# Rotation products taken from PSUM by VectorE, the first x tiles loaded into the residual buffer, three turned tiles, weights laid out by the host, and a new order table

### What is the reference?

```python
# x (16, 2048, 1024) f32; per sequence:
xn = rms_norm(x, ln1_w)
nq, nkc, nvc, nks, nvs, nkw, nvw, ngate, rq, rk, rv, rg = split(xn @ w_in)
q  = rope(rms_norm(nq, q_norm_w), pos)              # 8 heads of 64
kc, ks, kw = (rope(rms_norm(k, k_norm_w[i]), pos) for i, k in enumerate((nkc, nks, nkw)))
o_nsa = g0 * compressed_attention + g1 * selected_attention + g2 * window_attention
rq, rk = rope(rq, pos), rope(rk, pos) * 64 ** -0.5   # 4 retention heads
o_ret = silu(rg) * group_norm(chunkwise_retention(rq, rk, rv))
h = x + concat(o_nsa, o_ret) @ w_out
y = h + square(relu(rms_norm(h, ln2_w) @ w_up)) @ w_down

def rope(x, pos):          # x1, x2: the two halves of a head
    return concat(x1 * cos - x2 * sin, x2 * cos + x1 * sin)
```

### What was edited?

- ScalarE makes a bf16 tile only for the projection `kc` now. For the ten others VectorE reads the PSUM bank itself, two products from each bank, with the weight of the norm in the same instruction where there is one; the bank is free when VectorE has read it. ScalarE's squares stay.
- `turned` is three half tiles in turn, each with a semaphore of its own; a half is moved when it is there.
- In the first chunk the four tiles of x are loaded straight into `xh`, all four at the start, and used for the norm and the residual sum; `xr` serves from the second chunk on.
- The host lays the f32 weights out as tiles, so that each partition's 4096 numbers are contiguous in memory.
- `COURSE` and `PATIENCE` have other numbers, and the order of the steps within the projections is another. Some small tiles share memory (`rstd` is `ss`, one `hs`, `vcmpT` lies in `chot`).

```diff
 def proj_steps(m):
...
+         ("rn", m, "kc"), ("kvg", m, 0), ("rot", m, "kc"), ("proj", m, 1), ("proj", m, 2), ("kvg", m, 1), ("rn", m, "k"),
+         ("kvg", m, 2), ("rot", m, "k"), ("kvg", m, 3),
...
-PATIENCE = (19.8, 15.6, 46.3, 44.2, 6.9, 20.4, 17.2, 47.6)
+PATIENCE = (21.4, 49.4, 27.1, 36.1, 18.0, 24.5, 5.2, 2569.2)
 COURSE = {
     "a": (
-        (-0.010, 0.100, 0.200, 0.300, 0.275), (0.000, 0.250, 0.418, 0.765, 1.015),
+        (0.085, 0.186, 0.309, 0.434, 0.322), (-0.396, 0.198, 0.360, 0.708, 0.902),
...
-        qnb = [sb(f"qnb{i}", [128, CH], BF16) for i in range(3)]
+        qnb = sb("qnb", [128, CH], BF16)
-        turned = sb("turned", [128, 2, CH], BF16)
+        turned = [sb(f"turned{i}", [128, CH], BF16) for i in range(3)]
...
 # ScalarE, step proj
-                        act.activation(qnb[j % 3], bank[b], AF.Copy, scale=qkw[:, c:c + 1]).then_inc(*up("act_rope"))
-                    else:
-                        act.activation(qnb[j % 3], bank[b], AF.Copy).then_inc(*up("act_rope"))
-                    evac[b] = tok["qn", n, j] = at("act_rope")
+                        if j == 0:
+                            act.activation(qnb, bank[b], AF.Copy, scale=qkw[:, c:c + 1]).then_inc(*up("act_rope"))
+                            evac[b] = tok["qn", n] = at("act_rope")
...
 # VectorE
+                elif kind == "proj" and st[2] >= 1:
+                    dve.wait_ge(*ready)
+                    if name in WCOL:
+                        dve.wait_ge(*tok["sq", n, j])
+                    dve.wait_ge(*tok["turn_last",])
+                    def by(out, table):
+                        if name in WCOL:
+                            c = WCOL[name]
+                            return dve.scalar_tensor_tensor(out, bank[b], qkw[:, c:c + 1], table, ALU.mult, ALU.mult)
+                        return dve.tensor_tensor(out, bank[b], table, ALU.mult)
+                    if j % 2:
+                        by(ru, cos)
+                        by(rv2, sin).then_inc(*up("dve_rope"))
+                        evac[b] = at("dve_rope")
+                    else:
+                        by(rw, sin).then_inc(*up("dve_rope"))
...
+                            dve.tensor_tensor(ru, ru, rw, ALU.subtract).then_inc(*up("dve_rope"))
+                        by(rw, cos).then_inc(*up("dve_rope"))
+                        evac[b] = at("dve_rope")
...
+                            dve.tensor_tensor(rv2, rv2, rw, ALU.add).then_inc(*up("dve_rope"))
                 elif kind == "rot":
-                    dve.tensor_tensor(ru, first, cos, ALU.mult)
-                    dve.tensor_tensor(rv2, first, sin, ALU.mult).then_inc(*up("dve_rope"))
-                    dve.tensor_tensor(rw, second, sin, ALU.mult).then_inc(*up("dve_rope"))
...
+                        for half, out, r in ((0, ta, ru), (1, tb, rv2)):
+                            if ("moved", (halves + half) % 3) in tok:
+                                dve.wait_ge(*tok["moved", (halves + half) % 3])
...
+                                dve.tensor_tensor(out, r, rs[i], ALU.mult).then_inc(*up("dve_rope"))
...
 # GpSimd, first load of a weight
-                elif kind in ("A", "C", "R", "E", "F"):
-                    pool.dma_start(w8, cols(w_in_d, c0, c0 + 512)).then_inc(*up(name, 16))
...
+                    pool.dma_start(slot, wt_d[cache_row[kind] - 1]).then_inc(*up(name, 16))
 # SyncE
-                    for u in range(2):
-                        sp.dma_start(xr[u], x_d[0, r0:r0 + 128, :]).then_inc(*up(f"xr_in{u}", 16))
+                    for t in range(4):
+                        sp.dma_start(xh[:, t, :], x_d[0, t * 128:t * 128 + 128, :]).then_inc(*up(f"xh_in{t}", 16))
...
```

More of the change, by code:

```diff
@@ L349, in step @@
         elif kind == "ln":
-            if st[2] == "x":
+            if st[2] == "x" and n == 0:
+                ready = 5.0 + 1.5 * st[3]
+            elif st[2] == "x":
                 self.put(self.x, "xuse", n, st[3])
@@ L358, in step @@
             self.put(self.run("dve", 0.8, self.get("sd", *st[1:])), "rows", *st[1:])
-            if st[2] == "x":
+            if st[2] == "x" and n >= 1:
                 self.put(self.now["dve"] + 5.0, "xr", self.get("xuse", n, st[3]) + 2)
@@ L375, in step @@
             if TASKS[j] in WCOL:
-                self.put(self.run("act", 0.62, done), "sq", n, j)
-            done = self.run("act", 0.66, done, self.get("qn_read", j % 3))
+                done = self.run("act", 0.62, done)
+                self.put(done, "sq", n, j)
+            if j == 0:
+                done = self.run("act", 0.66, done, self.get("qn_read"))
+                self.put(done, "qn", n)
+            else:
+                done = self.run("dve", 1.4 if j % 2 else 2.1, done)
             self.put(done, *b)
-            self.put(done, "qn", n, j)
         elif kind == "vc":
@@ L396, in step @@
         elif kind == "rot" and st[2] == "kc":
-            b, done = self.dense(0.22, self.get("qn", n, 0))
-            self.run("dve", 0.72, self.get("qn", n, 0))
+            b, done = self.dense(0.22, self.get("qn", n))
+            self.run("dve", 0.72, self.get("qn", n))
             done = self.run("dve", 0.72, done)
             self.put(done, *b)
-            self.put(done, "qn_read", 0)
+            self.put(done, "qn_read")
             self.put(self.run("dve", 3.3, self.get("rs", n, "kc")), "roped", n, "kc")
         elif kind == "rot":
-            ja, jb = PAIRS[st[2]]
-            self.put(self.run("dve", 1.4, self.get("qn", n, ja)), "qn_read", ja % 3)
-            self.put(self.run("dve", 2.1, self.get("qn", n, jb)), "qn_read", jb % 3)
             ready = self.get("rs", n, st[2]) if st[2][0] != "r" else 0.0
-            self.put(self.run("dve", 0.8 if st[2] == "rk" else 2.1, ready), "turned", n, st[2])
+            self.put(self.run("dve", 1.4, ready), "turned", n, st[2])
         elif kind == "mv":
@@ L527, in step @@
                 b, done = self.dense(1.71, self.get("feat", n, "m", t), self.get("w", (f"O{nh}", n)))
-                done = self.run("dve", 0.72, done, self.get("xr", self.x))
+                done = self.run("dve", 0.72, done, self.get("xr", self.x) if n >= 1 else 0.0)
                 self.put(done, *b)
             self.put(done, "res", n, t)
-            self.put(done + 5.0, "xr", self.x + 2)
-            self.x += 1
+            if n >= 1:
+                self.put(done + 5.0, "xr", self.x + 2)
+                self.x += 1
         elif kind == "up":
@@ L634, in emit @@
             norms.append(st)
-        if st[0] == "ln" and st[2] == "x":
+        if st[0] == "ln" and st[2] == "x" and st[1] >= 1:
             xuses.append(("lnr",) + st[1:])
-        if st[0] == "wout":
+        if st[0] == "wout" and st[1] >= 1:
             xuses.append(st)
@@ L647, in open_ @@
             return False
-        if (st[0] == "wout" or st[0] == "ln" and st[2] == "x") and len(xuses) >= 2 and xuses[-2] not in past:
+        if st[0] == "ln" and st[3] == 0 and norms[-1][3] < 3:
+            return False
+        if (st[0] == "wout" or st[0] == "ln" and st[2] == "x") and st[1] >= 1 and len(xuses) >= 2 and xuses[-2] not in past:
             return False
@@ L686, in build @@
     x_d = din("x", [NB, S, D])
[L687 to L692, removed]
+    wb_d = din("w_b", [128, 2240])
+    wt_d = din("w_tiles", [25, 128, 4096])
     wk2_d = din("cmp_wk2", [256, 64])
@@ L789, in build @@
         hx = [sb(f"hx{i}", [128, 2, 64], F32) for i in range(2)]
-        hs = [sb(f"hs{i}", [128, 2, 64], F32) for i in range(2)]
+        hs = sb("hs", [128, 2, 64], F32)
         HT = [sb(f"HT{i}", [128, 2, 64], BF16) for i in range(2)]
@@ L871, in build @@
         xuse = [st[1:] if st[0] == "ln" else st[1:2] + ("r",) + st[2:]
-                for st in plan if (st[0] == "ln" and st[2] == "x") or st[0] == "wout"]
+                for st in plan if ((st[0] == "ln" and st[2] == "x") or st[0] == "wout") and st[1] >= 1]
         xnum = {u: i for i, u in enumerate(xuse)}
@@ L879, in order @@
                 use = st[1:] if st[0] == "lnr" and st[2] == "x" else (st[1], "r", st[2]) if st[0] == "wout" else None
-                if use is not None and xnum[use] + 2 < len(xuse):
+                if st[0] == "init":
+                    yield ("xl", 0)
+                    yield ("xl", 1)
+                if use is not None and use[0] >= 1 and xnum[use] + 2 < len(xuse):
                     yield ("xl", xnum[use] + 2)
@@ L951, in pe_program @@
                     b = ring("F")
-                    pe.wait_ge(*tok["qn", n, 0])
+                    pe.wait_ge(*tok["qn", n])
                     pe.wait_ge(*evac[b])
-                    pe.matmul(bank[b], rt, qnb[0], start=True, stop=True,
+                    pe.matmul(bank[b], rt, qnb, start=True, stop=True,
                               skip_group_check=True).then_inc(*up("pe_rope"))
@@ L1040, in pe_program @@
                         pe.wait_ge(*tok["kcmp", n])
-                        pe.wait_ge(*tok["roped", n, "k"])
```

(149 more changed lines are left out.)

127 lines of the change are left out of this document (35 added, 92 removed), and 54 rows, old and new, of the table COURSE.

### What did one profiled run look like?

How to read it: one execution, slowest core, us unless ns; L and a number is a source line. 1 busy time by engine, 2 the same in 40 slices (tenths; PEclk the granted TensorE clock), 3 DMA queues, 4 the chain that set the end, 5 groups by cost and what they waited for, 6 DMA issues and landing times.

```text
span 2032.4 us, 44654 instructions; the slowest of 8 cores (2010.2 to 2032.4 us)
## 1 busy us (share of the span) xinstructions
PE 1820.1 (90%) x13696; PEld 973.8 (48%) x13696; DVE 1081.1 (53%) x2585; ACT 1006.7 (50%) x2065; POOL 445.9 (22%) x423
## 2 busy tenths in 40 slices
PE   3557778998999999999999999999999999999799
PEld 2234334544554555545544455454554455554344
DVE  5457545674765366564647657464556526432222
ACT  3346443646572667547553455445474456553211
POOL 3120051142011320213211420223111230222122
PEclk9778889999999999999999999999999999999899
DMA  9976988779544345424454455333444334233442
GB/s 155 166 165 121 184 180 209 184 185 237 195 149 136 116 157 204 131 91 139 143 212 157 149 176 201 122 132 125 168 170 143 105 141 167 85 104 113 159 151 97
DMA packets 106544, 310.98 MB, mean 153 GB/s; under 512 B 15792, under 2 KB 66128, under 8 KB 81616
## 3 DMA queue, kind: packets, MB, share of 16 engines
q1 hardware_dynamic: 61440, 272.05, 39.3%
q0 software_dynamic: 44880, 36.09, 13.5%
HBM read 290.13 MB, written 43.57 MB: 164 GB/s over the span
## 4 chain that ended last, share of the span: by engine, by line
PE 66%; DVE 14%; issue 9%; DMA 5%; ACT 3%; POOL 1%; SPq 1%; DVEq 1%; ACTq 0%; POOLq 0%
PE pb L1202 18%; PE pb L1186 17%; PE pb L1050 6%; PE pb L921 5%; PE pb L1169 5%; PE pb L980 4%; PE pb L1090 4%; PE pb L903 2%; DMA sb_xr<-x 2%; DMA wcache<-sb_WS 1%; PE pb L1058 1%; DVE sb_ru L1510 1%; DVE sb_rw L1499 1%; DVE sb_rv L1525 1%; DMA sb_QT<-sb_turned 1%
## 5 line engine op out<-in xcount | busy, mean ns | idle before, releaser
L1361 ACT ACTIVATE sb_PT<-pb 128x512 bf16<-128x512 f32 (+2 forms) x832 | 434.6, 577 | 269.5 <-PE pb L1090 177.8
L1186 PE MATMUL pb<-sb_T8h,sb_WS 128*128 128x512 bf16 x2048 | 473.3, 382 | 17.6 <-ACT sb_relu_t L1395 5.5
L1202 PE MATMUL pb<-sb_WS,sb_actT 128*128 128x512 bf16 x2048 | 476.1, 384 | 12.7 <-DVE sb_xh L1747 7.6
L1851 POOL TENSOR_TENSOR sb_actT<-sb_relu_t 128x512 bf16<-128x512 f32 x256 | 275.5, 1078 | 684.5 <-ACT sb_relu_t L1395 684.0
L1747 DVE TENSOR_TENSOR sb_xh<-sb_xh,pb 128x512 f32<-128x512 f32 x256 | 173.8, 685 | 350.3 <-PE pb L1202 349.3
L1202 PEld LDWEIGHTS pb<-sb_WS,sb_actT 128*128 128x128 bf16 x2048 | 196.5, 99 | 237.7 <-issue 28.2
L1186 PEld LDWEIGHTS pb<-sb_T8h,sb_WS 128*128 128x128 bf16 x2048 | 195.4, 98 | 236.3 <-issue 26.3
L1395 ACT ACTIVATE sb_relu_t<-pb 128x512 f32<-128x512 f32 x256 | 152.5, 597 | 294.9 <-PE pb L1186 282.9
L1050 PE MATMUL pb<-sb_QT,sb_ksT 128*128 128x512 bf16 (+3 forms) x640 | 204.1, 353 | 11.7 <-DVE sb_kz L1674 4.6
L921 PE MATMUL pb<-sb_T8x,sb_WS 128*128 128x512 bf16 x704 | 173.7, 393 | 15.2 <-DMA sb_WS<-w_in 7.1
L1090 PEld LDWEIGHTS pb<-sb_vs_aug,sb_PT 128*128 128x128 bf16 x2176 | 128.7, 99 | 86.0 <-issue 19.1
(11 more groups left out here) (192 smaller groups left out, 2401.9 us busy)
## 6 DMA issues: line engine op xcount, KB each, us to landing
sb_WS<-wcache SPq DMA_DIRECT2D x168, 1024.0 KB, 5.9
sb_xr<-x SPq DMA_DIRECT2D x64, 512.0 KB, 4.6
wcache<-sb_WS SPq DMA_DIRECT2D x25, 1024.0 KB, 9.6
out<-sb_xh SPq DMA_DIRECT2D x32, 512.0 KB, 3.2
sb_WS<-w_in POOLq DMA_DIRECT2D x10, 1024.0 KB, 15.1
sb_WS<-w_up POOLq DMA_DIRECT2D x8, 1024.0 KB, 14.9
sb_WS<-w_down POOLq DMA_DIRECT2D x8, 1024.0 KB, 13.8
sb_QT<-sb_turned SPq DMA_DIRECT2D x128, 32.0 KB, 4.3
```

Of the source, the lines that this page charges most:

```text
L1186: mm = pe.matmul(bank[b], w[:, kc, fs * 128:(fs + 1) * 128], T8["h"][:, kc, :], start=kc == 0, stop=kc == 7, skip_group_check=True)
L1202: mm = pe.matmul(bank[b], actT[:, i, t * 128:(t + 1) * 128], w[:, i, :], start=i == 0, stop=i == 7, skip_group_check=True)
L1361: act.activation(PT[slot][:, lo:hi], bank[b][:, lo:hi], AF.Exp, scale=0.125).then_inc(*up("act_exp"))
L1851: pool.tensor_tensor(actT[:, i, :], relu_t[fs % 2], relu_t[fs % 2], ALU.mult).then_inc(*up("pool_up"))
```

### How long did it take before?

| | |
|---|---|
| time, median of three runs | 2026.38 us (2026.19 to 2029.8) |
| profiled execution, its own time | 2033.59 us |
| span of its slowest core (core 1) | 2032.4 us; other cores 2010.2 to 2025.3 us |
| busy, share of the span | PE 90%, DVE 53%, ACT 50%, POOL 22% |
| chain that ended last, by engine | PE 66%, DVE 14%, issue 9%, DMA 5%, ACT 3% |
| granted TensorE clock of the core, mean | 0.966 |
| converting load of a weight tile, issue to landing, median | w_in 15.1 us, w_up 14.9 us, w_down 13.8 us |
| load of a tile from the cache, issue to landing, median | 5.9 us |

### What happened to the run time?

The edit saved 0.56% of the run time.

| | before | after |
|---|---|---|
| time, median of 12 runs each, all counted | 2030.26 us | 2020.91 us |
| ratio after to before, 95% interval | | 0.9944 (0.9917 to 0.9971) |
| span of the slowest core, profiled execution | 2032.4 us | 2018.0 us |
| the same core (core 1) | 2032.4 us | 2015.5 us |

The change is worth 0.45% to 0.56%, 9 to 11 us, where 36 us were forecast.

The account below looks back on a forecast made before the run. TensorE was taken to bound the kernel from about 400 us on, so gains lay in the opening: 22, 12 and 2 us, 36 us off 2026, giving 1990 us, range 1960 to 2022.

Parts of the forecast that it names:

- forecast of 36 us: Whole kernel: total time taken off 2026 us, nearly all of it in the opening.
- x in place gives 22 us: Opening: most of ScalarE's 32.8 us wait for x goes with four x tiles loaded first; 22 us gained.
- term of 12 us: Moves of a turned pair (8.07 us) and late x load (14.69 us) shrink; about 12 us gained.
- Contiguous weight rows, put at 2 us gained: Converting weight loads may shorten with contiguous rows; 2 us gained, though no profile row prices it.
- The middle and the new order, at most 5 us: Middle and end, where TensorE bounds: change put at 0, at most 5 us either way, new order included.
- The feared stall: Projections wait in banks for VectorE, TensorE stalls 2 us more in each of eight chunks; opening's gain lost; 2042 us.
- 0.685 us was assumed: VectorE: a product reading PSUM costs what the residual sum reading PSUM costs, 0.685 us, so VectorE does no more.
- 55 us were put: ScalarE: ten of eleven copies go, 80 in all at 0.683 us each, about 55 us of busy time.

### Why was the prediction wrong in size?

**The main cause.** The kernel became faster by 0.45% to 0.56% because the rotation part (VectorE reading PSUM, three half tiles, the order of steps that goes with them) and the new numbers of the order table fit each other. With these two alone, and x and the weights loaded as before, the ratio was 0.9918 (0.9887 to 0.9949). Neither pays alone: the rotation part with the old numbers measured 1.0026 (1.0012 to 1.0041), the new numbers in the old kernel 2073.8 and 2075.4 us, some 2% slower; had the two simply added, about 1.023 would have come out. On core 1 the new numbers, on top of the rotation part, take TensorE's idle time from 205.8 to 190.1 us and its busy time, for the same matmuls, from 1830.3 to 1816.7 us: the granted clock, as a mean over the cores of all executions that the ratios count, rises from 0.964 to 0.973 (0.970 in the old kernel). The transfers of the opening, on which most of the forecast of 36 us rested, gave nothing: in the old order x and the weights together cost 0.67%, with the rotation part and the old numbers two executions came out 0.7% slower than the old kernel (0.26% without the transfers), and with both parts the ratio was 0.9944 with them and 0.9918 without. That the kernel came out faster, as forecast, is luck: the gain came from the fit of two parts, which the forecast put at nothing, at most 5 us.

**The step that failed first: x in place gives 22 us.** The forecast took the 32.8 us for which ScalarE waits for x as the opening's, and two thirds of it as gain. That row summed 400 us and three chunks. Only 17.0 us of it belong to the first chunk; 14.8 us are one wait for the late x load, which the forecast used again in its term of 12 us. The first chunk's wait did fall to 5.3 us, and the first projection starts at 22.95 us instead of 30.31, but the first rotation at 36.04 instead of 36.57, because the rotation's table of sines, `sin`, lands no earlier. With x moved alone, the first projection waited 9.78 us for its weight instead, and the kernel took 1.0020 (1.0004 to 1.0036) of the time. The prediction had said that the weights come no earlier than the transfers allow, and yet kept the 22 us.

**Contiguous weight rows, put at 2 us gained.** Alone in the old order they cost 1.55% (1.0132 to 1.0178). They removed the pauses between weight loads (the issue had waited 26.1 us in three times on one line) and so put five tiles in flight before x and the rotation tables had come: the first rotation moved from 36.6 to 57.4 us. With x first as well the cost was 0.67% (1.0047 to 1.0086).

**Shorter moves and a shorter late load, 12 us.** VectorE's waits for moves did fall, from 52.5 to 29.2 us over the run, though the moves on the chain of waits did not get shorter (19.56 us at the longest, 9.10 us before). In the first 400 us TensorE's idle time fell by 17.2 us with the rotation part alone. But that was not a gain at the end: with the old numbers the stretch from 400 to 1600 us gave much of it back, with idle time up from 63.0 to 72.4 us, and a slower clock took the rest: over the run TensorE was idle for 6.5 us less and busy for 10.2 us more (1830.3 against 1820.1), at a mean granted clock of 0.964 against 0.970. A late x load of 14.60 us stands in the chain of the changed kernel as one of 14.69 us did before.

**The middle and the new order, at most 5 us.** This term was missed about as widely as the first. On top of the rotation part the new numbers are worth the step from 1.0026 to 0.9918, about 1.1% or 22 us; the middle's idle time goes from 72.4 to 56.7 us. Of these 15.7 us, 7.4 us are TensorE's waits for the products that free the banks, which go from 16.8 to 9.4 us.

**The feared stall came.** The forecast feared that projections would wait in their banks for VectorE, at a cost of 2 us in each of eight chunks, 16 us in all. In the changed kernel TensorE's waits that end with such a product come to 26.1 us over the run, against 0.4 us before; other waits fell by more, so that its idle time over the run is 17.7 us less all the same (194.6 against 212.3). That the transfers, full as before, give back the opening was written down beside it; it happened, in part.

**What held.** A product cost 0.679 to 0.692 us from PSUM without a weight, where 0.685 us was assumed; with one it cost 0.742 to 0.750 us. VectorE is busy for 1081.0 us on the same core against 1081.1. ScalarE lost 45 us of busy time (55 us were put), and with the rotation part alone, in which these copies go, the kernel got no faster.

**Not settled.** Which half of the rotation part frees the opening, the products from PSUM or the three half tiles, was not tried apart. Why the old numbers lose in the middle with the new steps is shown in part by the waits for the products; what lowers the clock there was not tried. Whether the transfer parts still cost something in the new order is open, as the ratios 0.9918 and 0.9944 have intervals that overlap. The idle times and waits are those of one core in one execution of each kernel.

### What carries over to other kernels?

In this opening, full of transfers, moving one load ahead moved another back. In one like it, look for the last to land that the next step needs (a small table may be it, as `sin` was here), and price the change by that. A row of waits summed over a long stretch is not the wait of its first step: ask for the stretch that the change touches, and see that no wait is counted in two terms. Where all engines follow one fixed order, a part tried alone may lose and two together win, as they did here, so change the order with the part before it is judged.

### What was not expected of the hardware?

Converting loads with long rows put the same 36.09 MB on GpSimd's queue in 8240 packets instead of 44880, and the queue's share of the engines' time fell from 13.5% to 11.0% of the span. The time from issue to landing hardly fell (13.8 us in the median, against 13.8 to 15.1 us), but in the opening more were in flight: a small load beside them, `sin` (256 KB), took 24.3 us instead of 7.9. It was not the weights alone: `sin` took 17.7 us with x moved alone, and 20.5 us with the long rows alone. VectorE's product of a PSUM bank and an f32 table took 0.689 us, that of a bf16 tile and the same table 0.695 us, so the bf16 tile had bought no speed; the Trainium skill ("VectorE: DVE Perf Modes", section "Why PSUM operands drop a tier") has f32 with a PSUM operand at the base rate; the trace agrees in so far as the two times differ by under 1%.
